# Delta-rule steps: three reorderings of instructions on VectorE and ScalarE

**Trace summary.** The page is one execution under the profiler, slowest core; times in us unless marked ns, Lnnn a source line. Parts: engine busy times, 40 slices in busy tenths (PEclk is TensorE's granted clock), DMA queues, the critical chain, the costliest instruction groups (busy, mean ns, idle before and its releaser), DMA issues.

```text
span 1555.5 us, 29955 instructions; the slowest of 8 cores (1544.7 to 1555.5 us)
## 1 busy us (share of the span) xinstructions
PE 1428.4 (92%) x9431; PEld 840.2 (54%) x9476; DVE 1000.6 (64%) x1802; ACT 794.2 (51%) x1942; POOL 301.2 (19%) x298
## 2 busy tenths in 40 slices
PE   3989878889999899999899999989999999999997
PEld 2658646656665555565545555545545545554543
DVE  3788738888886687788632332334776656665668
ACT  3686646667775888888642333234412311320345
POOL 2322245555551000000002211221001001000000
PEclk9998879889998999999899999999999999999999
DMA  8700221121118114121892211219534132214124
GB/s 162 176 9 1 39 35 29 29 56 42 29 43 143 40 56 109 55 82 55 153 161 82 68 40 56 82 55 221 169 41 55 21 48 33 43 21 55 22 49 194
DMA packets 94290, 111.30 MB, mean 72 GB/s; under 512 B 6382, under 2 KB 77550, under 8 KB 94070
## 3 DMA queue, kind: packets, MB, share of 16 engines
q0 software_dynamic: 44768, 37.28, 17.2%
q1 hardware_dynamic: 47556, 71.27, 14.6%
q10 hardware_dynamic: 1816, 0.85, 0.2%
HBM read 115.62 MB, written 31.04 MB: 94 GB/s over the span
## 4 chain that ended last, share of the span: by engine, by line
PE 69%; DVE 9%; issue 5%; ACT 4%; DVEq 0%; POOL 0%; DMA 0%; ACTq 0%; POOLq 0%; SPq 0%
PE pb L113 67%; PE pb L116 2%; ACT vb L119 1%; DVE Sb L130 1%; DVE gtmp L122 1%; DVE kd L122 1%; DVE khT L122 1%; DVE kbg L122 1%; DVE B L1458 1%; ACT L119 1%; DVE vn L122 1%; DVE P L122 1%; ACT A L119 1%; ACT fE L119 0%; DVE obT L122 0%
## 5 line engine op out<-in xcount | busy, mean ns | idle before, releaser
L113 PE MATMUL pb<-hT,wsl 128*128 128x416 bf16 (+3 forms) x2336 | 413.4, 339 | 5.0 <-DVE cv L130 4.1
L113 PEld LDWEIGHTS pb<-hT,wsl 128*128 128x128 bf16 x2336 | 231.4, 101 | 176.3 <-issue 13.8
L119 ACT ACTIVATE preF<-pb 128x416 f32<-128x416 f32 x110 | 56.4, 522 | 277.6 <-PE pb L113 277.6
L113 PE MATMUL pb<-wsl,aT 128*128 128x512 bf16 (+1 forms) x733 | 162.7, 381 | 1.9 <-DVE aT L122 1.0
L122 DVE TENSOR_TENSOR x<-x,pb 128x512 f32<-128x512 f32 (+1 forms) x136 | 93.2, 686 | 57.0 <-PE pb L113 55.8
L113 PEld LDWEIGHTS pb<-wsl,aT 128*128 128x128 bf16 (+1 forms) x748 | 72.6, 98 | 91.6 <-issue 7.0
L122 DVE TENSOR_TENSOR aT<-gu,pb 128x416 bf16<-128x416 bf16 x110 | 61.9, 585 | 89.1 <-PE pb L113 52.9
L130 DVE SCALAR_TENSOR_TENSOR cv<-pb,pq,cv 128x384 f32<-128x384 f32 (+4 forms) x216 | 107.2, 563 | 18.4 <-ACT cv L119 18.4
L130 DVE SCALAR_TENSOR_TENSOR cvf<-preF,pw,cvf 128x2064 f32<-128x2064 f32 x44 | 104.2, 2368 | 4.6
L113 PE MATMUL pb<-hT,wfl 128*128 128x416 bf16 x320 | 74.2, 382 | 6.4 <-PEq L766 5.7
L122 DVE TENSOR_TENSOR P<-pb,P 128x512 bf16<-128x512 f32 (+1 forms) x83 | 55.6, 670 | 31.0 <-PE pb L113 30.4
(11 more groups left out here) (329 smaller groups left out, 2838.1 us busy)
## 6 DMA issues: line engine op xcount, KB each, us to landing
wsl<-w_ffn_in POOLq DMA_DIRECT2D x22, 512.0 KB, 7.6
xst<-xp SPq DMA_DIRECT2D x16, 512.0 KB, 14.3
Sg<-sg SPq DMA_DIRECT2D x16, 512.0 KB, 4.5
ng_s<-Sgn SPq DMA_DIRECT2D x16, 512.0 KB, 3.1
x1d<-xr SPq DMA_DIRECT2D x16, 512.0 KB, 5.2
x<-x1d SPq DMA_DIRECT2D x16, 512.0 KB, 17.7
xr<-xp SPq DMA_DIRECT2D x15, 512.0 KB, 4.6
y_p<-preF SPq DMA_DIRECT2D x15, 512.0 KB, 2.6
```

Source lines behind the costliest of these rows:

```text
L113: return pe.matmul(out, lhsT=lhsT, rhs=rhs, start=first, stop=last)
L119: return act.activation(out=out, in_=in_, func=func, **kw)
```

**Starting point.**

| | before |
|---|---|
| time, median of 3 runs | 1557.69 us (1557.43 to 1562.31) |
| profiled execution | 1557.3 us, span of its slowest core 1555.5 us |
| spans of the 8 cores | 1544.7 to 1555.5 us |
| TensorE matmul busy | 1428.4 us (92%) |
| VectorE busy | 1000.6 us (64%) |
| ScalarE busy | 794.2 us (51%) |
| GpSimd busy | 301.2 us (19%) |
| mean granted TensorE clock, slowest core | 0.960 |

**Task.**

```python
decay = jnp.exp(jnp.where(causal, G[..., :, None] - G[..., None, :], -jnp.inf))
kb = k * beta[..., None]
M = jnp.where(strict, jnp.einsum('bhid,bhjd->bhij', kb, k) * decay, 0.0)
T = lax.linalg.triangular_solve(eye + M, eye, left_side=True, lower=True)
u = jnp.einsum('bhij,bhje->bhie', T, v * beta[..., None])
w = jnp.einsum('bhij,bhjd->bhid', T, kb * jnp.exp(G)[..., None])
v_new = u - jnp.einsum('bhcd,bhde->bhce', w, S)
attn = jnp.einsum('bhid,bhjd->bhij', q, k) * decay
o = (jnp.einsum('bhcd,bhde->bhce', q * jnp.exp(G)[..., None], S)
     + jnp.einsum('bhij,bhje->bhie', attn, v_new))
S = (S * jnp.exp(gl)[..., None, None]
     + jnp.einsum('bhcd,bhce->bhde', k * jnp.exp(gl[..., None] - G)[..., None], v_new))
...
o_a = rmsnorm(o_a, onorm_a) * jax.nn.silu(za)
```

**Modification.** The order of three pairs of instructions is changed in the loops that issue a step; no instruction is added, removed or resized. On ScalarE the copy A of the second squaring (tile Q) is issued before the four scaled copies that make vb (tile U), and the two activations that form the inverse root of the output norm (tile R) before the copy of the state to bf16. On VectorE the four instructions that scale the output by that root (`dve_on`) go between the second and the third inverse sum instead of after the third.

```diff
@@ act_delta
                 if first:
                     act_eG(F)
+                if inv:
+                    act_A(Q, 1)
                 if fin_:
                     act_vk(U)
-                if inv:
-                    act_A(Q, 1)
                 if first:
                     act_El(F)
@@
                 if inv:
                     act_A(Q, 2)
                 if rec:
+                    act_norm_o(R)
                     act_Sbf(R)
-                    act_norm_o(R)
                 if first:
                     act_B0(F)
                     act_Eu(F)
@@ dve_delta
                 if inv:
                     dve_P(Q, 1)
-                    dve_P(Q, 2)
                 if rec:
                     dve_on(R)
+                if inv:
+                    dve_P(Q, 2)
                 if dec:
                     dve_dec_dt(b)
```

**Forecast.** TensorE was taken to pace the delta steps, so only its waits could be won: 4 to 4.5 us from an earlier B, less about 1 us for A ahead of vb, net about 3.3 us: 1554.3 us, range 1549.5 to 1558.5.

**After the run.** The edit hardly moved the run time (+0.34%).

| | before | after |
|---|---|---|
| time, median | 1557.72 us | 1564.73 us |
| ratio of the times, 95% interval | 1 | 1.0034 (1.0018 to 1.0050) |
| spans of the 8 cores, profiled execution | 1544.7 to 1555.5 us | 1549.3 to 1559.9 us |
| mean of the 8 spans | 1550.9 us | 1556.2 us |

What follows compares the result with a forecast made beforehand.

Steps and rivals of the forecast that it cites:

- The output in VectorE's idle time: Delta steps, VectorE: output moved ahead of the third inverse sum brings B 0.75 us sooner, TensorE's squaring 0.31 us.
- the one step without any fill: TensorE's first squaring, waiting 1.7 us for copy B with no projection fill in front: may gain about 0.8 us.
- The roots ahead of the state's copy: ScalarE: roots ready about 0.5 us earlier; the state's later copy has over 1 us of slack.
- A ahead of vb: ScalarE, before u/w products: buys nothing; starting with later input costs up to 0.1 us in 14 steps, about 1 us.
- The clock: TensorE's granted clock: a higher one named as the only source of gain beyond the summed terms; no size given.
- The strongest way to the slower side: ScalarE held by the roots, vb delayed 0.3 us a step: 1 to 2 us added, 1559 us; slower given 0.08.

**Why the prediction was wrong.**

The main cause: the two halves of the change cancel in TensorE's waits, 0.47 us gained and 0.43 us lost in a full-clock step (15.79 us before, 15.78 us after), and TensorE runs the early steps (the first 8 of the 16 delta steps), which come out differently timed, at a lower granted clock. Over these 8 the clock fell from 0.883 to 0.854, and over the last 8 from 0.998 to 0.990. The length of the steps times the missing share of the clock, the lost clock, rose from 15.9 to 21.5 us. A step that lost clock grew by about 0.7 us for each us of it, so the clock accounts for about 4 of the 5.2 us by which the 16 steps grew (258.6 to 263.8 us, an estimate from these numbers); the rest is most of all in the first of them, which grew by 0.9 us with hardly any more clock lost, and in the first with three fills. The kernel took 0.34% (0.18 to 0.50%) longer, 5.3 us. The forecast was 3.3 us less than before, 1554.3 us.

**The output in VectorE's idle time: mechanism right, size too small (0.31 us a step forecast, 0.47 us measured).** The forecast had VectorE scale the output between two inverse sums, bring the copy B forward and so free TensorE 0.3 us sooner in each step. That happened. In a full-clock step (granted clock 1.00, three fills) of before and then of after (TensorE; the last fill's start and length, then the squaring that waits for B):

```profile
396.70 1.57 PE L113 MATMUL pb<-hT,wfl 128*128 128x416 bf16 x8
398.58 0.22 PE L113 MATMUL pb<-A,B 128*128 128x128 bf16 x1 [0.31 <-DVE B L1458]
```

```profile
400.83 1.57 PE L113 MATMUL pb<-hT,wfl 128*128 128x416 bf16 x8
402.24 0.22 PE L113 MATMUL pb<-A,B 128*128 128x128 bf16 x1
```

The distance fell from 1.88 to 1.41 us, by 0.47 us. The idle time of 0.31 us that the profile gives was too short as a price, because a matmul that need not wait starts 0.16 us ahead of the modelled end of the one before it (402.24 against 400.83 + 1.57 = 402.40). With this part of the change and without the other on ScalarE (A behind vb, as before) a full-clock step took 15.33 us instead of 15.79, and the kernel 0.998 of its time. In the one step without any fill, where the forecast had about 0.8 us, the wait for B went from 1.7 to 1.1 us.

**The roots ahead of the state's copy.** The later copy of the state was waited for by nobody, as forecast. The output was forecast to begin as soon as the first of the two sums ends and to push the second by 0.3 us. It waited 0.24 us for the roots, and the second sum began 1.29 us behind the end of the first, 0.45 us later than in before (0.84 us). This cost nothing, as forecast: TensorE waited 2.4 us for P in before and 2.2 us in after. The roots and the output were not tested apart from each other. VectorE in after:

```profile
397.42 0.69 DVE L122 TENSOR_TENSOR P<-pb,P 128x512 bf16<-128x512 f32 x1 [0.19 <-PE pb L113]
398.36 1.13 DVE L130 SCALAR_TENSOR_TENSOR on<-pb,sc,onA_bc 128x128 bf16<-128x128 f32 x4 [0.24 <-ACT sc L119]
399.40 0.68 DVE L122 TENSOR_TENSOR P<-pb,P 128x512 bf16<-128x512 f32 x1
```

**A ahead of vb: forecast at 0.1 us a step or less, measured at 0.42 to 0.46 us.** This was the step that failed first. The change has ScalarE make the copy A ahead of the four scaled copies vb. The forecast argued that both copies are needed before the u/w products, so that their order could cost only what the later input costs. That part is indeed 0.11 us: ScalarE starts the pair 12.88 us behind the step's wT, against 12.77 us in the kernel that has the rest of the change and vb first. The missing part is on TensorE. It waits for four semaphores one after the other, with that of vb first and that of A last. In before A came last and was waited for last. In after vb comes last, and only then are the three other waits worked off, long satisfied, one every 0.106 us. ScalarE and TensorE in after:

```profile
407.31 0.60 ACT L119 ACTIVATE A<-pb 128x512 bf16<-128x512 f32 x1 [0.59 <-PE pb L113]
...
407.80 1.14 ACT L119 ACTIVATE vb<-pb,sca 128x128 bf16<-128x128 bf16 x4
...
409.40 0.22 PE L113 MATMUL pb<-vb,P 128*128 128x128 bf16 x1 [0.78 <-ACT vb L119]
```

vb ends at 408.94 us, and the product starts 0.46 us later. With nothing but vb's wait put last the distance was 0.14 us and the full-clock step 15.46 instead of 15.78 us. Putting A's wait first in the kernel before made its step 0.33 us longer. With A ahead of vb as the only change the full-clock step took 16.25 us and the kernel 1.0092 of its time. So 0.47 us of gain met 0.43 us of loss (0.11 + 0.32), and the full-clock step stayed where it was.

The Trainium skill bears on how such a wait is read: Perfetto Trace Analysis, in "Sequencer-only Instruction (DRAIN, etc)", says that the profiler reports only the execution of such an instruction and not its wait. The trace agrees: the four waits are records of 0.051 us, and the first stands at 408.974 us, behind vb's end, although the preceding fill was over before that.

**The clock: taken for an upside, it was the cost.** The forecast spoke of the clock only as a possible gain. Nearly all early steps have no fill ahead of u/w, and TensorE waits there 1.8 to 2.1 us in before (1.3 us in the first) and 2.2 to 2.3 us in after. In before they have a clock of 0.90 or less, but for one step on three of the eight cores. That this wait goes with the low clock was shown by filling it: with a projection fill moved there in the kernel before, the clock of most early steps went to 1.00, the step from 16.9 to 15.5 us, and the kernel to 0.9927 (0.9911 to 0.9943) of its time, though TensorE's waits between 250 and 460 us only fell from 23.8 to 21.7 us in sum. That lengthening the wait can cost clock was shown by the kernel before with A's wait put first: mostly 0.3 to 0.5 us more of waiting a step, no other work moved, and the clock of the first 8 steps fell from 0.883 to 0.846. The change on top of the moved fill cost 0.72%: the wait went from 0.36 to 0.79 us, the clock back from 1.00 to 0.90 in most early steps, and the step from 15.5 to 17.0 us, while early steps at a clock of 1.00 took 15.5 to 15.6 us with the change and 15.5 us, once 15.85 us, without.

The Trainium skill has the general picture: TensorE: Matmul & The Clock Gate, in "HAM oscillation — how this bites in real kernels", describes matmul kernels whose waits between bursts take the clock down again and again. The trace agrees: the clock is 0.90 in one early step after another of before, and 1.00 in most of them where the hole is filled.

What stays open is which timing of the steps gives which clock. The length of the wait does not settle it: with vb ahead of A again the waits are those of before and the full-clock step is shorter, and still the clock of the first 8 steps is 0.856 and individual steps take 15.3 or 18.9 us; in before itself one step with a wait of 1.80 us ran at 1.00 on three cores and at 0.90 on five; and the wait of 0.78 us that after has in its steps with three fills left their clock at 1.00 on seven of eight cores. Each of the five other kernels with the hole left open, after among them, lost 4 to 9 us more to the clock than before, with a full-clock step that was shorter, longer or (in after) the same. That before has a favourable timing, which any shift of the early steps breaks, fits these numbers, but it was not tested by itself.

**The strongest way to the slower side** was named in the forecast: ScalarE held by the second squaring, vb delayed by 0.3 us a step, 1559 us. The place was right, the reason only in part (0.11 of 0.43 us), and it was given too small a chance, because what the change does to the clock was not in the sum.

**What to carry to other kernels.**

Put the wait for the semaphore that arrives last at the end of a list of waits, and look at the list again whenever a producer's order is changed: here it was worth 0.32 us a step. Before pricing a reordering, look for waits of TensorE in stretches where its clock already dips; there, with 0.3 to 0.5 us of added idle time a step, three of the early steps became 1.7 to 1.9 us longer in the mean of the cores, and a filler matmul in the hole is worth more than the order of the copies (0.73% here, against 0.2% for the best reordering). Price a wait of TensorE by the distance between starts, not by the idle time of the row.

**What the runs showed of the hardware that was not expected.**

- A wait of TensorE's queue that is already satisfied still takes 0.106 us; three of them added 0.32 us behind the last arrival in the full-clock steps, and 0.32 to 0.47 us in the early ones.
- The idle time that the profile gives ahead of a matmul is short by the overlap of two matmuls, here 0.16 us with a fill ahead of it: a wait shown as 0.31 us was worth 0.47 us.
- The granted clock reacts to small differences: waits that were mostly 0.3 to 0.5 us longer a step took the clock of 8 steps from 0.883 to 0.846, and the change on top of the moved fill (a wait of 0.79 instead of 0.36 us) took it from 1.00 to 0.90 in most of the steps concerned. Even in the steps with three fills one core of after fell to 0.90, and its steps went from 15.8 to 17.0 us, with waits no longer than on the other cores.
- In this comparison it was not the sum of the waits that counted for the clock: with the fill moved in the kernel before, broken up into shorter ones that sum to 21.7 instead of 23.8 us in the same stretch, they left most of the early steps at 1.00.
